# Causal depthwise convolution of the q/k columns: from diagonal-weight matmuls on TensorE to GpSimd and VectorE

## The chip, the cores and the metric

The program runs on all 8 cores of one Trainium2 chip, one sequence of the batch on each core; the cores do not talk to each other. The metric is the device time in microseconds of the slowest core. The engines of a core are called PE (TensorE, matrix products into the eight PSUM banks), ACT (ScalarE), DVE (VectorE), POOL (GpSimd) and SP (SyncE, which here only issues DMAs). Each engine works through its own instructions in program order; engines wait for each other on semaphores.

## The reference

```
x = x + 1/2 * SwiGLU(RMSNorm(x));  h = RMSNorm(x);  z = h @ w_in           # 8192 x 1024 per core, z has 2568 columns
qk = silu(causal_depthwise_conv(z[..., 1024:1536], conv_w, conv_b))        # 4 taps, 512 channels
q  = qk[..., :256];  k = qk[..., 256:] * 64 ** -0.5                         # 4 heads of 64
gates i, f (8 columns), v and o (512 columns each): chunkwise mLSTM -> y_b
u * (W_s LayerNorm(v) + b) of gelu(z[..., :1024]) -> y_a
x = x + concat(y_a, y_b) @ w_out;  x = x + 1/2 * SwiGLU(RMSNorm(x));  out = RMSNorm(x)
```

The convolution gives channel c at token t the value cb[c] + the sum over k of cw[k, c] * z[t - 3 + k, c], with zeros ahead of the first token.

## The kernel before

The 8192 tokens go through in 16 tiles of NT = 512 tokens. A tile passes, one after the other, through a first feed-forward block (`ffn`), the mixer (`mixer`), a second feed-forward block, and the final norm. Weights lie in HBM in bf16 blocks (made from the f32 inputs by casting DMAs that POOL issues, nearly all of them before and during tile 0) and are read again for every tile into a ring of four buffers (`ring`); `prefetch` keeps two blocks ahead. Every operation is recorded by `S.add(engine, fn, reads, writes)`; an engine's order is the order of these calls, and every wait follows from the names in `reads` and `writes`. A wait on the own engine is made as well where one instruction of ACT, DVE or POOL reads what the one before it wrote.

The mixer of a tile begins with `gates` (8 gate columns, their logarithms and cumulative sums on PE). Then come, in this order:

- `qk_proj(j)` for j = 0 to 3, of 128 channels each, with the channels on the partitions and the 512 tokens along the free axis. PE makes z in PSUM bank j % 2 by 8 matmuls (L623); ACT copies it to `zq[:, j, 3:515]` (L627), whose first three columns hold the last three tokens of the tile before; PE makes the convolution in bank 2 + j % 2 by 4 matmuls (L631) with 128 x 128 diagonal weights `dgw`, each on `zq` shifted by one more token; POOL copies the last three tokens to the front (L634); ACT applies Silu with the bias `cb` (L637 and L640 for q, the two halves of the partitions into two planes of `qz`; L644 for k, into `qkT`).
- `vm_proj(c)` for c = 0 to 3, of 128 tokens each: 8 matmuls into bank 2 + c % 2 (L660), which DVE scales into `vaug` (L663). The third, vm_proj(2), takes the bank of the first and so waits for that DVE instruction.
- `u_proj(g)` (L674, Gelu on ACT L677), `vs_proj(c)` (L684, ACT L689 and L691), `ln_stats`, `k_tr(c)` (transposes of `qkT`, L650, ACT L653), `o_proj(jo)` (L739, L742).
- the chunk stages `e_a`, `sgu_chunk`, `e_b`, `e_b2`, `e_c`, and the output projection with w_out (L902, added to x by L906).

In tile 0 each of these steps is followed by one or two pairs of casting DMAs on POOL's queue (`drain_conv`), for the weights of the second feed-forward block.

Of the kernel before, what the change touches and what calls it, by code (L numbers as in the profile page):

```python
# [7 lines left out]
BF16 = mybir.dt.bfloat16  # L8
AF = mybir.ActivationFunctionType
ALU = mybir.AluOpType  # L10
# [6 lines left out]
NT = 512  # L17
# [127 lines left out]
def build_program(T, stop_after=9, skip=0, mstop=99, estop=99, debug=False):  # L145
# [3 lines left out]
    S = Sched()  # L149
# [31 lines left out]
    def sb(name, shape, dt=F32):  # L181
        return nc.alloc_sbuf_tensor(name, list(shape), dt).ap()
# [11 lines left out]
    ssq = sb("ssq", [128, 16])  # L194
    rstd = sb("rstd", [128, 16])
    gcol = sb("gcol", [128, 3, 8])
    zq = sb("zq", [128, 4, NT + 4], BF16)
    dgw = sb("dgw", [128, 16, 128], BF16)
    qkT = sb("qkT", [128, 4, NT], BF16)
    ktok = sb("ktok", [128, NCH, 256], BF16)  # L200
    qz = sb("qz", [128, 4, NT], BF16)
# [14 lines left out]
    identf = sb("identf", [128, 128])  # L216
# [10 lines left out]
    cw = sb("cw", [128, 4, 4])  # L227
    cb = sb("cb", [128, 4])
# [24 lines left out]
    psb = bank[0:6]  # L253
    psT = bankb[6]
    ps7 = bank[7]
    PS = lambda i: ("ps", i)
# [26 lines left out]
    def conv_in(b, c0):  # L283
# [4 lines left out]
          writes=XALL(0), dma=("xld", 0))  # L288
# [15 lines left out]
    for k in range(4):  # L304
# [9 lines left out]
          writes=("wsg32",), dma=("consts",), total=True)  # L314
    S.add("sp", lambda e: e.dma_start(out=biasB, in_=sgub_d.partition_broadcast(128)),
          writes=("biasB",), dma=("consts",), total=True)
# [29 lines left out]
    for g in range(0 if not (skip & 4) else 4, 4):  # L346
        S.add("pe", lambda e, g=g: e.transpose(out=psb[4][:, g * 128:(g + 1) * 128],
                                               in_=wsg32[:, g, :], identity=identf),
              reads=(XB1, "wsg32", "identf"), writes=(PS(4),))
    S.add("dve", lambda e: e.tensor_copy(out=WmT32, in_=psb[4].rearrange("p (g s) -> p g s", g=4)),  # L350
          reads=(PS(4),), writes=(XB1,))
    S.add("dve", lambda e: e.memset(WmT32[64:128, :, 0:64], 0.0), reads=(XB1,), writes=(XB1,))
    S.add("dve", lambda e: e.tensor_copy(out=WmT, in_=WmT32), reads=(XB1,), writes=("WmT",))
    for g in range(4):
        S.add("pe", lambda e, g=g: e.matmul(psb[5][:, g * 128:(g + 1) * 128], lhsT=onesf,
                                            rhs=WmT32[:, g, :], start=True, stop=True),
              reads=(XB1, "onesf"), writes=(PS(5),))
    for g in range(4):
        S.add("dve", lambda e, g=g: e.scalar_tensor_tensor(
            out=T2[:, g, :], in0=psb[5][:, g * 128:(g + 1) * 128], scalar=lnbc[:, g:g + 1],  # L360
            in1=biasB[:, g, :], op0=ALU.mult, op1=ALU.add),
            reads=(PS(5), "lnbc", XB1b, "biasB"), writes=("T2",))
    S.add("dve", lambda e: e.tensor_copy(out=lngB, in_=lngc.unsqueeze(2).to_broadcast([128, 4, 128])),
          reads=("lngc",), writes=("lngB",))
    for j in range(4):
        for k in range(4):
            S.add("dve", lambda e, j=j, k=k: e.tensor_scalar(out=dgw[:, j * 4 + k, :], in0=identf,
                                                             scalar1=cw[:, j, k:k + 1], scalar2=None, op0=ALU.mult),
                  reads=("identf", ("cw", k)), writes=("dgw",))

    def conv_gu_blocks(n, fps):
        for fp in fps:
# [207 lines left out]
    def mixer(i, pipe=None):  # L580
# [38 lines left out]
        def qk_proj(j, slot):  # L619
            RS = ("ring", slot)  # L620
            pz = psb[j % 2]
            for k in range(8):
                S.add("pe", lambda e, k=k: e.matmul(  # L623
                    pz, lhsT=ring[slot][:, k * 512 + j * 128:k * 512 + (j + 1) * 128], rhs=hT[:, k, :],
                    start=(k == 0), stop=(k == 7)), reads=(RS,) + HTALL, writes=(PS(j % 2),))
            ZQ = ("zq", j)
            S.add("act", lambda e: e.activation(out=zq[:, j, 3:NT + 3], in_=pz, func=AF.Copy),  # L627
                  reads=(PS(j % 2),), writes=(ZQ,))
            pc = psb[2 + j % 2]
            for tp in range(4):  # L630
                S.add("pe", lambda e, tp=tp: e.matmul(  # L631
                    pc, lhsT=dgw[:, j * 4 + tp, :], rhs=zq[:, j, tp:NT + tp],
                    start=(tp == 0), stop=(tp == 3)), reads=(ZQ, "dgw"), writes=(PS(2 + j % 2),))
            S.add("pool", lambda e: e.tensor_copy(out=zq[:, j, 0:3], in_=zq[:, j, NT:NT + 3]),  # L634
                  reads=(ZQ,), writes=(ZQ,))
            if j < 2:
                S.add("act", lambda e: e.activation(out=qz[0:64, 2 * j, :], in_=pc[0:64, :], func=AF.Silu,  # L637
                                                    bias=cb[0:64, j:j + 1]),
                      reads=(PS(2 + j % 2), "cb"), writes=(("qz", 2 * j),))
                S.add("act", lambda e: e.activation(out=qz[64:128, 2 * j + 1, :], in_=pc[64:128, :],  # L640
                                                    func=AF.Silu, bias=cb[64:128, j:j + 1]),
                      reads=(PS(2 + j % 2), "cb"), writes=(("qz", 2 * j + 1),))
            else:
                S.add("act", lambda e: e.activation(out=qkT[:, j, :], in_=pc, func=AF.Silu,  # L644
                                                    bias=cb[:, j:j + 1]),
                      reads=(PS(2 + j % 2), "cb"), writes=(("qkT", j),))

        def k_tr(c):
            for jj in range(2):
# [203 lines left out]
        for j in range(4):  # L853
            qk_proj(j, slot)
            drain_conv(1)
# [39 lines left out]
        for c in range(NCH):  # L895
            for dh in range(2):
# [4 lines left out]
                for m in range(8):  # L901
                    S.add("pe", lambda e, m=m, c=c, slot=slot, po=po: e.matmul(  # L902
                        po, lhsT=yT[:, m, c * 128:(c + 1) * 128], rhs=ring[slot][:, m * 512:(m + 1) * 512],
                        start=(m == 0), stop=(m == 7)),
                        reads=(RS, ("yTa", c)) + tuple(("yTb", c, hh) for hh in range(4)), writes=(PS(pi),))
                S.add("dve", lambda e, c=c, dh=dh, po=po: e.tensor_tensor(  # L906
                    out=xt[:, c, dh * 512:(dh + 1) * 512], in0=po, in1=xt[:, c, dh * 512:(dh + 1) * 512],
# [21 lines left out]
    if debug:  # L929
# [13 lines left out]
        for name, (ap, rres) in dumps.items():  # L943
            dd = nc.dram_tensor("dbg_" + name, list(ap.shape), ap.dtype, kind="ExternalOutput").ap()
            S.add("sp", lambda e, dd=dd, ap=ap: e.dma_start(out=dd, in_=ap), reads=tuple(rres),
                  writes=(("dbgd", name),), dma=("dbg",), total=True)
# [26 lines left out]
```

How the kernel before makes its waits and increments, by code:

```python
            def run(engname, handle):  # L103
                waited = {}
                for op in per_eng[engname]:
                    for d in op.deps:
                        if d.is_dma:
                            val = 16 * self.dma_counts[d.dma_key] if d.dma_total else d.dma_val
                            sem, key = dsem[d.dma_key], ("d", d.dma_key)
                        else:
                            sem, val, key = esem[d.eng], d.sigval, ("e", d.eng)
                        if waited.get(key, 0) < val:
                            handle.wait_ge(sem, val)
                            waited[key] = val
                    ins = op.fn(handle)
                    if op.is_dma:
                        ins.then_inc(dsem[op.dma_key], 16)
                    elif op.signal:
                        ins.then_inc(esem[op.eng], 1)
                if engname == "sp":
                    for k in final_waits:
                        handle.wait_ge(dsem[k], 16 * self.dma_counts[k])
```

## Time and profile before

| | |
|---|---|
| runs of the kernel | 6560.15 and 6936.48 us (median 6748.31) |
| profiled execution | 6570.73 us; the span of its slowest core (core 4) is 6569.1 us |
| spans of the eight cores | 6500.9 to 6569.1 us |
| mean granted TensorE clock | 0.879 to 0.884 of full speed |
| matmuls, and those of the convolution (L631) | 24844, of them 256 |
| share of the chain that ended last | PE 67%, ACT 8%, DVE 7%, issue 6%, DMA 5%, POOL 3% |

All views are of core 4. "Busy" of an engine is the time in which one of its instructions is under way. A PE group of 8 matmuls on 512 columns shows 1.89 us at the full granted clock, of which the last 0.16 us lies beside the start of the next group, so that groups follow each other every 1.73 us. A wait is the idle time of an engine ahead of an instruction, put down to whoever released it. The clock column of a table of windows is the granted TensorE clock: 1.00 is 2.4 GHz, 0.50 is 1.2 GHz.

### The profile page before, as it was taken

The numbers are of one execution on the slowest core, as the hardware profiler recorded it, in microseconds if no ns is written. First come the engines' busy times: TensorE is split into PE (matmuls) and PEld (weight loads), VectorE is DVE, ScalarE is ACT, GpSimd is POOL, SyncE is SP. The second block draws the span as 40 slices with busy tenths as digits, with TensorE's granted clock in tenths as the row PEclk, the third lists the DMA queues.
The fourth block names the chain that finished last, engine by engine and source line by source line (L and its number), as shares of the span: only waits on it lengthen the run. The fifth ranks groups of instructions, "written<-read, shape, count | busy, mean of one in ns | idle before, by whom it ended". The sixth has DMA issues, their size and how long they took to land.

```text
span 6569.1 us, 71332 instructions; the slowest of 8 cores (6500.9 to 6569.1 us)
## 1 busy us (share of the span) xinstructions
PE 5136.3 (78%) x24844; PEld 2409.7 (37%) x24844; DVE 1781.7 (27%) x3400; ACT 1597.8 (24%) x3425; POOL 335.9 (5%) x533
## 2 busy tenths in 40 slices
PE   0556969888696987969788696987969698796978
PEld 0223434334343443434334343443434344343433
DVE  0112222232222323322232222323322232332223
ACT  0022231222313222231222313222231322223132
POOL 2001010000101000010000101000010100001000
PEclk9977979889897998979889897998989799897989
DMA  9977414324242332414223241432324233232322
GB/s 112 182 100 145 163 63 157 112 88 144 89 169 75 127 131 104 153 65 155 112 88 144 89 181 63 164 114 93 144 88 168 76 131 128 106 151 76 135 109 88
DMA packets 170925, 785.85 MB, mean 120 GB/s; under 512 B 19792, under 2 KB 72528, under 8 KB 94800
## 3 DMA queue, kind: packets, MB, share of 16 engines
q1 hardware_dynamic: 110736, 739.34, 30.5%
q0 software_dynamic: 59840, 41.96, 6.3%
q8 instruction: 207, 3.39, 0.2%
q14 instruction: 142, 1.16, 0.1%
HBM read 789.66 MB, written 75.51 MB: 132 GB/s over the span
## 4 chain that ended last, share of the span: by engine, by line
PE 67%; ACT 8%; DVE 7%; issue 6%; DMA 5%; POOL 3%; another core or an unknown queue 2%; SPq 1%; DVEq 0%; ACTq 0%; POOLq 0%
PE bank L545 18%; PE bank L550 17%; PE bank L565 17%; DMA ring<-wsc 5%; PE bank L902 3%; PE bank L623 2%; PE bank L739 2%; PE bank L660 2%; PE bank L684 2%; PE bank L498 1%; ACT tmpA L726 1%; PE bank L674 1%; DVE Rst L774 1%; PE bank L631 1%
## 5 line engine op out<-in xcount | busy, mean ns | idle before, releaser
L545 PE MATMUL bank<-hT,ring 128*128 128x512 bf16 x5632 | 1410.1, 396 | 233.9 <-DMA ring<-wsc 185.6
L550 PE MATMUL bank<-hT,ring 128*128 128x512 bf16 x5632 | 1361.6, 385 | 0.0
L565 PE MATMUL bank<-wdb,actb 128*128 128x512 bf16 x5632 | 1238.6, 379 | 0.0
L557 DVE TENSOR_TENSOR actb<-sgs,bank 128x512 bf16<-128x512 f32 x704 | 484.1, 688 | 2261.0 <-PE bank L550 2207.9
L555 ACT ACTIVATE sgs<-bank 128x512 f32<-128x512 f32 x704 | 420.3, 597 | 2625.1 <-PE bank L545 2624.7
L545 PEld LDWEIGHTS bank<-hT,ring 128*128 128x128 bf16 x5632 | 562.9, 101 | 947.0 <-issue 328.4
L550 PEld LDWEIGHTS bank<-hT,ring 128*128 128x128 bf16 x5632 | 562.0, 100 | 701.9 <-issue 65.7
L565 PEld LDWEIGHTS bank<-wdb,actb 128*128 128x128 bf16 x5632 | 547.6, 98 | 646.5
L571 DVE SCALAR_TENSOR_TENSOR xb<-bank,xb 128x512 f32<-128x512 f32 x512 | 353.6, 691 | 650.0 <-PE bank L565 648.7
L477 ACT ACTIVATE junk<-xb 128x1024 bf16<-128x1024 f32 x256 | 269.6, 1053 | 681.6 <-DVE xb L571 275.4
L791 PE MATMUL bank<-vaug,wTt 128*128 128x129 bf16 x256 | 61.0, 294 | 391.8 <-ACT hn L832 391.8
L902 PE MATMUL bank<-ring,yT 128*128 128x512 bf16 x1024 | 265.5, 422 | 0.0
L634 POOL COPY zq<-zq 128x3 bf16<-128x3 bf16 x64 | 12.0, 188 | 4882.4 <-PE bank L631 4882.4
L498 PE MATMUL bank<-ident,htok 128*128 128x128 bf16 x1536 | 127.9, 231 | 166.8 <-DVE htok L488 162.2
L501 DVE TENSOR_TENSOR hT<-bank,gcol 128x1024 bf16<-128x1024 bf16 x192 | 234.2, 1220 | 64.4 <-PE bank L498 62.2
L722 PE MATMUL bank<-WmT,vhat 128*128 128x128 bf16 x256 | 36.6, 292 | 228.1 <-POOL vhat L718 228.1
L498 PEld LDWEIGHTS bank<-ident,htok 128*128 128x128 bf16 x1536 | 100.2, 103 | 230.1 <-issue 219.2
L791 PEld LDWEIGHTS bank<-vaug,wTt 128*128 128x128 bf16 x256 | 32.3, 130 | 414.8 <-issue 414.8
L774 DVE SCALAR_TENSOR_TENSOR Rst<-Rst,dcol,bank 64x129 f32<-64x129 f32 x256 | 89.3, 349 | 340.4 <-POOL Sbf L767 314.8
L623 PE MATMUL bank<-hT,ring 128*128 128x512 bf16 x512 | 159.1, 468 | 0.0
L902 PEld LDWEIGHTS bank<-ring,yT 128*128 128x128 bf16 x1024 | 108.3, 108 | 136.8 <-issue 48.1
L832 ACT ACTIVATE hn<-bank,sc 128x128 bf16<-128x128 f32 x256 | 94.0, 367 | 237.2 <-DVE sc L825 217.2
(130 smaller groups left out, 3315.9 us busy)
## 6 DMA issues: line engine op xcount, KB each, us to landing
ring<-wsc SPq DMA_DIRECT2D x464, 1024.0 KB, 5.9
wdb<-wdsc SPq DMA_DIRECT2D x64, 1536.0 KB, 8.1
wdb<-wdsc SPq DMA_DIRECT2D x64, 1280.0 KB, 10.7
xb<-x SPq DMA_DIRECT2D x16, 2048.0 KB, 18.6
out<-xb SPq DMA_DIRECT2D x16, 2048.0 KB, 7.7
wsc<-ffn_w_gate POOLq DMA_DIRECT2D x22, 512.0 KB, 58.6
wsc<-ffn_w_up POOLq DMA_DIRECT2D x22, 512.0 KB, 64.1
wdsc<-ffn_w_down POOLq DMA_DIRECT2D x4, 1536.0 KB, 71.0
```

The source lines that it names most:

```text
L477: S.add("act", lambda e: e.activation(out=junk, in_=xt[:, c, :], func=AF.Square, accum_out=ssq[:, col:col + 1]), reads=(X,), writes=("junk ...
L498: S.add("pe", lambda e, k=k: e.transpose(out=pt[:, k * 128:(k + 1) * 128], in_=hb[:, k * 128:(k + 1) * 128], identity=ident), reads=(HB, " ...
L501: S.add("dve", lambda e: e.tensor_tensor(out=hT[:, :, c * 128:(c + 1) * 128], in0=pt.rearrange("p (k t) -> p k t", k=8), in1=gcol[:, gi, : ...
L545: S.add("pe", lambda e, k=k, slot=slot, f2=f2, pg=pg: e.matmul(pg, lhsT=ring[slot][:, k * 256 + f2 * 128:k * 256 + f2 * 128 + 128], rhs=hT ...
L550: S.add("pe", lambda e, k=k, slot=slot, f2=f2, pu=pu: e.matmul(pu, lhsT=ring[slot][:, 2048 + k * 256 + f2 * 128:2048 + k * 256 + f2 * 128 ...
L555: S.add("act", lambda e, pg=pg, sg=sg: e.activation(out=sg, in_=pg, func=AF.Silu), reads=(PS(f0 % 2),), writes=(("sgs", f0 % 2),))
L557: S.add("dve", lambda e, pu=pu, sg=sg, fp=fp: e.tensor_tensor(out=actb[:, fp, :], in0=sg, in1=pu, op=ALU.mult), reads=(PS(2 + f0 % 2), ("s ...
L565: S.add("pe", lambda e, fp=fp, c=c, dh=dh, po=po: e.matmul(po, lhsT=actb[:, fp, c * 128:(c + 1) * 128], rhs=wdb[:, fp, dh * 512:(dh + 1) * ...
L571: S.add("dve", lambda e, c=c, dh=dh, po=po: e.scalar_tensor_tensor(out=xt[:, c, dh * 512:(dh + 1) * 512], in0=po, scalar=0.5, in1=xt[:, c, ...
L623: S.add("pe", lambda e, k=k: e.matmul(pz, lhsT=ring[slot][:, k * 512 + j * 128:k * 512 + (j + 1) * 128], rhs=hT[:, k, :], start=(k == 0), ...
L774: S.add("dve", lambda e, h=h, j=j, p0=p0: e.scalar_tensor_tensor(out=Rst[p0:p0 + 64, j, 0:129], in0=Rst[p0:p0 + 64, j, 0:129], scalar=dcol ...
L902: S.add("pe", lambda e, m=m, c=c, slot=slot, po=po: e.matmul(po, lhsT=yT[:, m, c * 128:(c + 1) * 128], rhs=ring[slot][:, m * 512:(m + 1) * ...
```

## The change

The diagonal weights and the four matmuls of each `qk_proj` go. After ACT's copy to `zq`, which is now f32, POOL makes the first tap and adds the bias in one instruction into an f32 buffer `cacc` (two of them, by j % 2); DVE adds the other three taps, each with one instruction that reads `zq` and `cacc` and writes `cacc`; ACT applies Silu from `cacc` in place of the PSUM bank, with no bias. The program order of everything else stays.

```diff
--- before.py
+++ after.py
@@ -194,8 +194,8 @@
     ssq = sb("ssq", [128, 16])
     rstd = sb("rstd", [128, 16])
     gcol = sb("gcol", [128, 3, 8])
-    zq = sb("zq", [128, 4, NT + 4], BF16)
-    dgw = sb("dgw", [128, 16, 128], BF16)
+    zq = sb("zq", [128, 4, NT + 3])
+    cacc = [sb("cacc%d" % i, [128, NT]) for i in range(2)]
     qkT = sb("qkT", [128, 4, NT], BF16)
     ktok = sb("ktok", [128, NCH, 256], BF16)
     qz = sb("qz", [128, 4, NT], BF16)
@@ -362,11 +362,6 @@
             reads=(PS(5), "lnbc", XB1b, "biasB"), writes=("T2",))
     S.add("dve", lambda e: e.tensor_copy(out=lngB, in_=lngc.unsqueeze(2).to_broadcast([128, 4, 128])),
           reads=("lngc",), writes=("lngB",))
-    for j in range(4):
-        for k in range(4):
-            S.add("dve", lambda e, j=j, k=k: e.tensor_scalar(out=dgw[:, j * 4 + k, :], in0=identf,
-                                                             scalar1=cw[:, j, k:k + 1], scalar2=None, op0=ALU.mult),
-                  reads=("identf", ("cw", k)), writes=("dgw",))
 
     def conv_gu_blocks(n, fps):
         for fp in fps:
@@ -626,24 +621,25 @@
             ZQ = ("zq", j)
             S.add("act", lambda e: e.activation(out=zq[:, j, 3:NT + 3], in_=pz, func=AF.Copy),
                   reads=(PS(j % 2),), writes=(ZQ,))
-            pc = psb[2 + j % 2]
-            for tp in range(4):
-                S.add("pe", lambda e, tp=tp: e.matmul(
-                    pc, lhsT=dgw[:, j * 4 + tp, :], rhs=zq[:, j, tp:NT + tp],
-                    start=(tp == 0), stop=(tp == 3)), reads=(ZQ, "dgw"), writes=(PS(2 + j % 2),))
+            ca = cacc[j % 2]
+            CA = ("cacc", j % 2)
+            S.add("pool", lambda e: e.tensor_scalar(
+                out=ca, in0=zq[:, j, 0:NT], scalar1=cw[:, j, 0:1], scalar2=cb[:, j:j + 1],
+                op0=ALU.mult, op1=ALU.add), reads=(ZQ, ("cw", 0), "cb"), writes=(CA,))
+            for tp in range(1, 4):
+                S.add("dve", lambda e, tp=tp: e.scalar_tensor_tensor(
+                    out=ca, in0=zq[:, j, tp:NT + tp], scalar=cw[:, j, tp:tp + 1], in1=ca,
+                    op0=ALU.mult, op1=ALU.add), reads=(ZQ, ("cw", tp), CA), writes=(CA,))
             S.add("pool", lambda e: e.tensor_copy(out=zq[:, j, 0:3], in_=zq[:, j, NT:NT + 3]),
                   reads=(ZQ,), writes=(ZQ,))
             if j < 2:
-                S.add("act", lambda e: e.activation(out=qz[0:64, 2 * j, :], in_=pc[0:64, :], func=AF.Silu,
-                                                    bias=cb[0:64, j:j + 1]),
-                      reads=(PS(2 + j % 2), "cb"), writes=(("qz", 2 * j),))
-                S.add("act", lambda e: e.activation(out=qz[64:128, 2 * j + 1, :], in_=pc[64:128, :],
-                                                    func=AF.Silu, bias=cb[64:128, j:j + 1]),
-                      reads=(PS(2 + j % 2), "cb"), writes=(("qz", 2 * j + 1),))
+                S.add("act", lambda e: e.activation(out=qz[0:64, 2 * j, :], in_=ca[0:64, :], func=AF.Silu),
+                      reads=(CA,), writes=(("qz", 2 * j),))
+                S.add("act", lambda e: e.activation(out=qz[64:128, 2 * j + 1, :], in_=ca[64:128, :],
+                                                    func=AF.Silu), reads=(CA,), writes=(("qz", 2 * j + 1),))
             else:
-                S.add("act", lambda e: e.activation(out=qkT[:, j, :], in_=pc, func=AF.Silu,
-                                                    bias=cb[:, j:j + 1]),
-                      reads=(PS(2 + j % 2), "cb"), writes=(("qkT", j),))
+                S.add("act", lambda e: e.activation(out=qkT[:, j, :], in_=ca, func=AF.Silu),
+                      reads=(CA,), writes=(("qkT", j),))
 
         def k_tr(c):
             for jj in range(2):
```

In these listings a row is an instruction or several alike, with the semaphores it waits for in brackets; `bank` is a PSUM bank, `ring` a weight block. Line numbers are those of the kernel before or of the changed one. First PE's own order, from the last gate matmul to the second bank wait of `vm_proj`, before:

```order
L605 MATMUL bank<-lt,selB 128x2
L623 MATMUL bank<-hT,ring 128x512 [waits d_31]
L623 MATMUL bank<-hT,ring 128x512 x7
L631 MATMUL bank<-zq,dgw 128x512 [waits s_act]
L631 MATMUL bank<-zq,dgw 128x512 x3
L623 MATMUL bank<-hT,ring 128x512 x8
...
L660 MATMUL bank<-ring,hT 128x512 [waits s_act]
L660 MATMUL bank<-ring,hT 128x512 x7
L660 MATMUL bank<-ring,hT 128x512 [waits s_dve]
```

The same place on PE in the changed kernel, where L618 is the projection of q and k and L656 that of v:

```order
L600 MATMUL bank<-lt,selB 128x2
L618 MATMUL bank<-hT,ring 128x512 [waits d_31]
L618 MATMUL bank<-hT,ring 128x512 x15
L618 MATMUL bank<-hT,ring 128x512 [waits s_act]
L618 MATMUL bank<-hT,ring 128x512 x7
L618 MATMUL bank<-hT,ring 128x512 [waits s_act]
L618 MATMUL bank<-hT,ring 128x512 x7
L656 MATMUL bank<-ring,hT 128x512 [waits d_26]
L656 MATMUL bank<-ring,hT 128x512 x15
L656 MATMUL bank<-ring,hT 128x512 [waits s_dve]
L656 MATMUL bank<-ring,hT 128x512 x7
```

The convolution matmuls and their four waits for ACT are gone; two waits for ACT stand ahead of the third and fourth projection, and the wait for DVE ahead of the third `vm_proj` has stayed.

DVE's order from the gates to the statistics of the gating branch, before:

```order
L609 TENSOR_TENSOR t1t<-bank,gts 128x16 [waits s_pe,s_dve]
L663 TENSOR_TENSOR vaug<-bank,kap 128x4x128 [waits s_pe,s_act,s_pool]
L663 TENSOR_TENSOR vaug<-bank,kap 128x4x128 [waits s_pe] x3
L699 TENSOR_SCALAR mu_t<-st 128x4 [waits s_act]
```

And in the changed kernel:

```order
L604 TENSOR_TENSOR t1t<-bank,gts 128x16 [waits s_pe,s_dve]
L630 SCALAR_TENSOR_TENSOR cacc<-zq,cw,cacc 128x512 [waits s_act,s_pool]
L630 SCALAR_TENSOR_TENSOR cacc<-zq,cw,cacc 128x512 [waits s_dve] x2
L630 SCALAR_TENSOR_TENSOR cacc<-zq,cw,cacc 128x512 [waits s_act,s_pool]
L630 SCALAR_TENSOR_TENSOR cacc<-zq,cw,cacc 128x512 [waits s_dve] x2
L630 SCALAR_TENSOR_TENSOR cacc<-zq,cw,cacc 128x512 [waits s_act,s_pool]
L630 SCALAR_TENSOR_TENSOR cacc<-zq,cw,cacc 128x512 [waits s_dve] x2
L630 SCALAR_TENSOR_TENSOR cacc<-zq,cw,cacc 128x512 [waits s_act,s_pool]
L630 SCALAR_TENSOR_TENSOR cacc<-zq,cw,cacc 128x512 [waits s_dve] x2
L659 TENSOR_TENSOR vaug<-bank,kap 128x4x128 [waits s_pe] x4
```

Twelve instructions stand now ahead of the four that empty the banks of `vm_proj`.

ACT's order in the four `qk_proj` of the changed kernel (L622 is the copy to `zq`, L636, L638 and L641 are the Silus):

```order
L622 ACTIVATE zq<-bank 128x512 [waits s_pe,s_pool]
L636 ACTIVATE qz<-cacc 64x512 [waits s_dve,s_pool]
L638 ACTIVATE qz<-cacc 64x512
L622 ACTIVATE zq<-bank 128x512 [waits s_pe]
L636 ACTIVATE qz<-cacc 64x512 [waits s_dve]
L638 ACTIVATE qz<-cacc 64x512
L622 ACTIVATE zq<-bank 128x512 [waits s_pe]
L641 ACTIVATE qkT<-cacc 128x512 [waits s_dve]
L622 ACTIVATE zq<-bank 128x512 [waits s_pe]
L641 ACTIVATE qkT<-cacc 128x512 [waits s_dve]
```

The order of copies and Silus is that of before; the Silus wait for DVE where they waited for PE.

## Rows read from the trace of the kernel before

**Rows 1.** The page: busy time of the engines; chain that ended last.
```profile
PE 5136.3 (78%) x24844; PEld 2409.7 (37%) x24844; DVE 1781.7 (27%) x3400; ACT 1597.8 (24%) x3425; POOL 335.9 (5%) x533
...
PE 67%; ACT 8%; DVE 7%; issue 6%; DMA 5%; POOL 3%; another core or an unknown queue 2%; SPq 1%; DVEq 0%; ACTq 0%; POOLq 0%
```

**Rows 2.** Timeline of PE, tile 7: start, us, work, idle before and releaser.
```profile
3205.19 3.57 PE L623 MATMUL bank<-hT,ring 128*128 128x512 bf16 x8
3209.61 1.87 PE L631 MATMUL bank<-zq,dgw 128*128 128x512 bf16 x4 [0.84 <-ACT zq L627]
...
3223.38 7.07 PE L660 MATMUL bank<-ring,hT 128*128 128x512 bf16 x32
3230.29 3.62 PE L674 MATMUL bank<-hT,ring 128*128 128x512 bf16 x16
```

**Rows 3.** Timeline of PE, tile 8: first projection and first vm_proj.
```profile
3597.07 3.16 PE L623 MATMUL bank<-hT,ring 128*128 128x512 bf16 x8
...
3613.74 2.53 PE L660 MATMUL bank<-ring,hT 128*128 128x512 bf16 x11
```

**Rows 4.** Timeline of ACT, tile 7.
```profile
3208.86 0.60 ACT L627 ACTIVATE zq<-bank 128x512 bf16<-128x512 f32 x1 [2.38 <-PE bank L623]
3211.55 1.28 ACT L637 ACT_TABLE_LOAD   x1 [2.09 <-PE bank L631]
...
3233.61 1.08 ACT L677 ACTIVATE ug<-bank 128x512 bf16<-128x512 f32 x2
```

**Rows 5.** Timeline of DVE, tile 7.
```profile
3225.45 0.69 DVE L663 TENSOR_TENSOR vaug<-bank,kap 128x512 bf16<-128x512 f32 x1 [19.77 <-PE bank L660]
...
3261.26 0.80 DVE L774 SCALAR_TENSOR_TENSOR Rst<-Rst,dcol,bank 64x129 f32<-64x129 f32 x2
```

**Rows 6.** Groups by line and form, whole span: busy us, mean ns.
```profile
L511 DVE SCALAR_TENSOR_TENSOR xb<-xb,rstd,gfin 128x1024 f32<-128x1024 f32 x64 | 82.2, 1285 | 7.7 <-DVE rstd L509 0.5
...
L774 DVE SCALAR_TENSOR_TENSOR Rst<-Rst,dcol,bank 64x129 f32<-64x129 f32 x256 | 89.3, 349 | 340.4 <-POOL Sbf L767 314.8 <-DVE Rst L774 11.9
L729 POOL TENSOR_TENSOR tmpB<-tmpA,T 128x512 f32<-128x512 f32 x64 | 80.7, 1261 | 312.9 <-ACT tmpA L726 312.9
...
L718 POOL TENSOR_SCALAR vhat<-vgs,rs_t,nmr_t 128x512 bf16<-128x512 f32 x64 | 49.1, 767 | 0.0
...
L691 ACT ACTIVATE junk<-vgs 128x512 bf16<-128x512 f32 x64 | 40.3, 629 | 6.1 <-ACT vgs L689 0.4
...
L363 DVE COPY lngB<-lngc 128x512 f32<-128x512 f32 x1 | 0.4, 415 | 0.0
```

**Rows 7.** Windows, tile 7: length, busy of each engine, clock, DMA share, GB/s.
```profile
3190.00:3192.00 2.00, 0.52 (x9) 0.35 (x7) 1.82 (x2) 1.03 (x2) 0.00 (x0) 1.00 0.00 0
3192.00:3194.00 2.00, 0.00 (x0) 0.00 (x0) 0.92 (x3) 0.41 (x3) 0.00 (x0) 0.87 0.01 4
3194.00:3196.00 2.00, 1.01 (x8) 0.78 (x8) 0.83 (x1) 0.00 (x0) 0.00 (x0) 0.50 0.00 0
```

**Rows 8.** Timeline of PE: restarts after a wait, tiles 2 and 5.
```profile
1122.01 3.35 PE L545 MATMUL bank<-hT,ring 128*128 128x512 bf16 x8 [6.30 <-DMA ring<-wsc]
1125.20 1.89 PE L550 MATMUL bank<-hT,ring 128*128 128x512 bf16 x8
...
2300.06 3.57 PE L545 MATMUL bank<-hT,ring 128*128 128x512 bf16 x8 [6.59 <-DMA ring<-wsc]
2303.43 3.18 PE L550 MATMUL bank<-hT,ring 128*128 128x512 bf16 x8
```

**Rows 9.** POOL and PE in tile 0: casting DMAs, and who waits.
```profile
497.83 0.87 POOL L264 DMA_DIRECT2D wsc<-ffn_w_gate  x1 [89.36 <-issue]
...
510.25 0.58 PE L722 MATMUL bank<-WmT,vhat 128*128 128x128 bf16 x4 [74.58 <-POOL vhat L718]
```

**Rows 10.** Waits of PE after tile 0: us in total, times, longest.
```profile
PE bank L545 <- DMA ring<-wsc: 55.6, 14, 6.7
```

## The prediction

> **What bounds the kernel now.** I read the page first. PE is busy for 78% of the span and carries 67% of the chain that ended last; DVE stands at 27% and POOL at 5% [rows 1]. That invites the change, but it is an average over stages, so the timeline of one mixer decides. From tile 1 on the tiles are alike (390 us apart), and I take tile 7, at 3205 us.
>
> In its q/k stretch the engines take turns: 8 projection matmuls, ACT's copy, 0.84 us of idle PE, 4 convolution matmuls, and so on; the first vm_proj starts 18.19 us after the first projection [rows 2]. In tile 8, where the clock rose earlier, it is 16.67 us [rows 3]. The 13 tiles in which both starts can be read lie between 16.67 and 18.33, mean 17.6. DVE has nothing to do there for 19.77 us and then empties the first vm_proj bank at once, at 3225.45 [rows 5], before PE wants that bank again: the 32 vm_proj matmuls run without a gap [rows 2]. ACT's copy starts 0.10 us after PE's last matmul and PE follows ACT 0.15 us after its end [rows 2, 4]; I use 0.13 us for each hand-over.
>
> **What goes.** Per tile 16 matmuls and four waits of 0.84 us. All of it is on the path: 16 matmuls at 0.216 us at the full clock (1.73 us per 8) and 4 x 0.84 make 6.8 us, more where the clock is at 1.2 GHz. The 16 diagonal builds at the start of the program go too; PE stands there for weights anyway, so I give them nothing.
>
> **What comes: one chain over four engines.** For each j: ACT copy 0.60 [rows 4]; POOL one-input f32 instruction with two per-partition scalars 0.77, the form of L718 [rows 6]; DVE three instructions; ACT Silu. For DVE's instruction (two f32 inputs from SBUF, per-partition scalar, 512 columns) there is no row of that size, but two of that kind: L774 with 129 columns takes 0.349 us and L511 with 1024 takes 1.285 us [rows 6]. That is 1.046 ns per column, and 0.75 us at 512. Bounds: 0.415 us, the f32 copy of that size [rows 6], and 1.285 us. I take 0.75. Each of the three waits for the one before it; two L774 together show 0.80 us, so 0.10 lies between [rows 5], and the three make 2.45 us. POOL's bounds are 0.77 and the two-input 1.261 us [rows 6]; the first is the same form.
>
> Up to the Silu, j costs 0.60 + 0.13 + 0.77 + 0.13 + 2.45 + 0.13 = 4.21 us. The Silu from SBUF is put at 0.63 us like L691 [rows 6]; two in a row on ACT start some 0.12 us before the other has ended (two Gelus in 1.08 us [rows 4]), so two Silus and the next copy add 1.02 us, a single one 0.51. The first also waits for its table load of 1.28 us, which starts only once its input is there [rows 4].
>
> ACT is in order: copy j+1 stands behind Silu j, and Silu j waits for DVE. So the four chains do not overlap. From copy 0 to copy 3: 3 x 4.21 + 1.28 + 1.02 + 1.02 + 0.51 = 16.5 us. From copy 3 to the end of DVE's last tap: 0.60 + 0.13 + 0.77 + 0.13 + 2.45 = 4.1 us.
>
> **Where it meets PE.** PE itself gets through quickly: the third and fourth projection need only copies 0 and 1, and two vm_proj have free banks. The third needs DVE to have emptied the first, and that instruction now stands behind all twelve taps, as the order listing shows. It starts after tap 12, takes 0.69, and 0.13 later PE goes on: 16.5 + 4.1 + 0.82 = 21.4 us after copy 0 began. Copy 0 begins 3.67 us after the first projection in tile 7 [rows 2, 4], 3.6 on the mean; in all 25.0 us. Before, the third vm_proj began 17.6 + 16 x 0.216 = 21.05 us after it. So this point comes **3.9 us later** per tile. PE, which will have finished its second vm_proj some 16 us after the start, then has about 9 us of idle time.
>
> **The clock.** In tile 7 PE stopped at about 3190.5 us; the granted clock fell from 2.4 to 1.2 GHz within 3192 to 3194, before PE had started again [rows 7]. An idle time of 9 us is over twice as long, so the third vm_proj will start at 1.2 GHz. What that costs I take from PE's restarts after waits for weights: 8 matmuls show 3.35 us instead of 1.89, then 1.89 again, a loss of 1.46 us; the dearest show 3.57 and 3.18, a loss of about 2.9 [rows 8]. Ten such restarts in tiles 1 to 11, after 2.8 to 6.8 us of idle, lose 1.4 to 2.9, mean 2.25 us. I add **2.25 us**; bounds 0 and 3.4 (16 matmuls all at 1.2 GHz).
>
> The Trainium skill (TensorE: Matmul & The Clock Gate, The HAM clock gate) has the array start at half rate after an idle spell and return to full rate once it has been kept busy. By it the gap that this change opens costs clock beside the waiting. The restarts in this trace agree, with their 1.4 to 2.9 us.
>
> **The sum.** 6.15 us per tile. Nothing behind takes it back: u_proj follows in order, and the rest of the mixer is a chain of its own. Tile 0 is the exception: there PE waits 74.58 us for POOL, which cannot issue its casting DMAs until 497.83 us [rows 9]; that wait belongs to the DMA backlog, and a delay of 6 us ahead of it vanishes. 15 x 6.15 = 92 us. The profiled execution took 6570.73 us, so I forecast 6663 us, 1.4% slower. The two runs shown are 6560.15 and 6936.48; my number stands against the first and the profiled one, and not against their median of 6748.31, which one long run pulls up. A measurement of this kernel can tell about 2% from no change, 131 us; the forecast is within that.
>
> **A rule against the change.** L511 reads two f32 tensors from SBUF and takes 1.285 us for 1024 columns [rows 6]. The Trainium skill (Vector Engine (DVE) Microarchitecture Reference, Points that are easy to get wrong) states that such an instruction with two non-bf16 SBUF sources runs at half the throughput. By it L511 would already be at its halved rate and so would be my 0.75 us, or the rule does not hold for this form; either way the measured row decides. The same page (Measured stream behaviour on trn2) gives a slower rate for f32 streams that start on an odd word; no row here shows that, and taps 1 and 3 or 2 will start so.
>
> **Rivals.**
> 1. *Taps at half rate.* Price as if 512 columns took L511's 1.285 us: 12 x 0.535 = 6.4 us more per tile, 15 x 12.6 = 188 us, 6759 us, 2.9% slower. For it: no tap of this size is in the trace. Against: L511, the same form, does 1024 columns in that time. The rule just named would give it if a tap ran at half L511's rate. 0.06.
> 2. *A longer chain than costed*, by 1 to 5 us per tile: odd starts at DVE, POOL nearer its two-input 1.26 us (4 x 0.49 = 2.0 us), longer hand-overs (13 of them on the path). 6680 to 6740 us. It passes 2% from 8.7 us per tile, that is 2.6 us more than my sum, or 0.97 us per tap. 0.22, half of it beyond 2%.
> 3. *Part of it is taken back.* PE waits 55.6 us after tile 0 for weight blocks [rows 10]; if a later mixer let these arrive in time, or if the clock loss did not come, 34 to 56 us would fall away: 6607 to 6630 us. Against: those waits lie in the first feed-forward block, behind x loads that follow the end of a tile. 0.10.
> 4. *Not slower, or faster.* If the vector chain stayed hidden, PE would run the 48 matmuls up to the third vm_proj in about 10.4 us plus 2.25 for the clock, 8.4 us less than 21.05: 15 x 8.4 = 126 us, 6445 us. It decides by the chain: it gives no loss once 21.4 falls by 3.9 us, which wants taps of 0.43 us. That is the time of a one-input copy [rows 6], and the order of DVE's queue keeps the bank behind the taps. 0.04.
> The forecast itself has 0.58.
>
> **Numbers.** Range: from 6600 us (case 3, or a sum of 2 us per tile) to 6750 us (nearly case 1), which leaves out most of cases 1 and 4 and the top of case 2. Slower by over 2%: all of case 1, half of case 2 and a little of the forecast's own spread, 0.19. Faster by over 2%: 0.02. Within 2%: 0.79.
>
> **What would show it.** 768 tap instructions on DVE with a mean near 750 ns and 64 x 4 on POOL near 770 ns; a wait of PE ahead of the third vm_proj on DVE `vaug`, near 9 us, in 16 tiles; a second, of about 3 us, ahead of the fourth projection on ACT `zq`; 8 to 16 matmuls at 1.2 GHz after the long one; 25 us from the first projection to the third vm_proj; tile 0's later wait for POOL shorter by as much as its mixer is late. I am wrong if the taps are far from 0.75 us, if ACT gets past the Silus without waiting for DVE, or if the tile-to-tile distance grows by less than 3 or more than 9 us.

## The result

The changed kernel is slower. In over half of the runs of either kernel the cores of one die (four of the eight cores) or of both ran at a lower granted clock and the run took some per cent longer (medians over all runs: 7236.19 us changed, 7039.96 before), and the times, ratios and mean spans below leave such runs or dies out. What remains is 6649.73 to 6717.46 us for the changed kernel (five runs) and 6551.45 to 6593.4 us for the kernel before (three runs). The ratio, from four of the five and the three, is 1.0185, with a 95% interval of 1.0104 to 1.0267. The profiled execution took 6714.43 us, against 6570.73. "Mean span" below is the median, over dies, of the mean span of a die's four cores: 6542 us before (22 dies, in runs beside x1 to x4; within 10 us of that on the two other chips used), **6629 us** changed (17 dies), 87 us more.

The page of the changed kernel, busy time and chain:

```profile
PE 5120.2 (76%) x24588; PEld 2398.9 (36%) x24588; DVE 1917.0 (29%) x3576; ACT 1593.7 (24%) x3425; POOL 385.1 (6%) x597
...
PE 64%; DVE 9%; ACT 7%; issue 7%; DMA 5%; POOL 3%; another core or an unknown queue 2%; SPq 1%; DVEq 0%; ACTq 0%; POOLq 0%
```

Beside [rows 1]: PE has its 256 matmuls less but only 16 us less busy time, DVE has 135 us more, and the chain holds less PE and more DVE. PE now waits where it worked before. The waits of PE show where (slowest core, core 5; us in total, times, longest):

```profile
PE bank L540 <- DMA ring<-wsc: 237.2, 19, 111.8
PE bank L718 <- POOL vhat L714: 204.7, 29, 66.4
PE bank L493 <- DVE htok L483: 155.5, 89, 3.3
PE bank L656 <- DVE vaug L659: 126.2, 16, 9.3
...
PE bank L618 <- ACT zq L622: 53.0, 16, 4.0
```

The wait for `vaug` is new, once per tile. That for `zq` took the place of four short ones per tile. The timeline of PE in tile 7, which answers to [rows 2]:

```profile
3249.60 7.77 PE L618 MATMUL bank<-hT,ring 128*128 128x512 bf16 x24
3260.82 3.07 PE L618 MATMUL bank<-hT,ring 128*128 128x512 bf16 x8 [3.45 <-ACT zq L622]
3263.68 4.16 PE L656 MATMUL bank<-ring,hT 128*128 128x512 bf16 x16
3275.16 5.22 PE L656 MATMUL bank<-ring,hT 128*128 128x512 bf16 x16 [7.31 <-DVE vaug L659]
3280.21 3.62 PE L670 MATMUL bank<-hT,ring 128*128 128x512 bf16 x16
```

Three projections run at once, the fourth waits for copy 1, two vm_proj follow, and then PE stands 7.31 us until DVE has emptied the first bank. The third vm_proj starts 25.56 us after the first projection, and its 16 matmuls take 5.05 us until the next group begins instead of 3.45. DVE and ACT in the same tile (DVE first), beside [rows 5] and [rows 4]:

```profile
3254.92 2.47 DVE L630 SCALAR_TENSOR_TENSOR cacc<-zq,cw,cacc 128x512 f32<-128x512 f32 x3 [4.84 <-POOL cacc L626]
3261.72 2.46 DVE L630 SCALAR_TENSOR_TENSOR cacc<-zq,cw,cacc 128x512 f32<-128x512 f32 x3 [4.33 <-POOL cacc L626]
3267.23 2.46 DVE L630 SCALAR_TENSOR_TENSOR cacc<-zq,cw,cacc 128x512 f32<-128x512 f32 x3 [3.04 <-POOL cacc L626]
3271.95 2.46 DVE L630 SCALAR_TENSOR_TENSOR cacc<-zq,cw,cacc 128x512 f32<-128x512 f32 x3 [2.25 <-POOL cacc L626]
3274.33 1.28 DVE L659 TENSOR_TENSOR vaug<-bank,kap 128x512 bf16<-128x512 f32 x2
```

```profile
3253.27 0.60 ACT L622 ACTIVATE zq<-bank 128x512 f32<-128x512 f32 x1 [2.38 <-PE bank L618]
3257.48 1.28 ACT L636 ACT_TABLE_LOAD   x1 [3.61 <-DVE cacc L630]
3258.77 0.63 ACT L636 ACTIVATE qz<-cacc 64x512 bf16<-64x512 f32 x1
3259.43 0.63 ACT L638 ACTIVATE qz<-cacc 64x512 bf16<-64x512 f32 x1
3260.08 0.60 ACT L622 ACTIVATE zq<-bank 128x512 f32<-128x512 f32 x1
```

Each of the two engines waits for the other: DVE is idle 2.25 to 4.84 us ahead of each group of taps, ACT 3.6 us ahead of the Silu of each j, while copy 1, whose input PE had ready, stands behind Silu 0. That DVE is busy for only 29% of the span does not help, because its instructions here form one chain with those of the other engines.

The granted clock in the long wait and after it (windows of tile 7: length, busy of PE, PEld, DVE, ACT, POOL, clock, DMA share, GB/s), beside [rows 7]:

```profile
3268.00:3270.00 2.00, 0.00 (x0) 0.00 (x0) 1.50 (x2) 0.21 (x1) 0.17 (x1) 1.00 0.03 12
3270.00:3272.00 2.00, 0.00 (x0) 0.00 (x0) 0.05 (x1) 0.90 (x2) 0.78 (x2) 0.90 0.00 0
3272.00:3274.00 2.00, 0.00 (x0) 0.00 (x0) 1.79 (x3) 0.00 (x0) 0.00 (x0) 0.50 0.00 0
3274.00:3276.00 2.00, 0.84 (x3) 0.32 (x4) 1.61 (x3) 0.63 (x1) 0.59 (x3) 0.50 0.00 0
3276.00:3278.00 2.00, 2.00 (x6) 0.73 (x5) 0.00 (x0) 0.00 (x0) 0.00 (x0) 0.50 0.03 8
3278.00:3280.00 2.00, 2.00 (x10) 0.84 (x9) 0.69 (x1) 0.00 (x0) 0.20 (x1) 0.89 0.00 0
```

It falls to 1.2 GHz in the wait and is back at 2.4 GHz some 3 us after PE has started again.

Two distances within a tile serve as the measure in all that follows, both from the first projection matmul: to the **third vm_proj**, and to the **first u_proj**, as means over tiles 1 to 15. They are hardly touched by where weights arrive late elsewhere. The table takes them from the six cores whose traces have every record of these matmuls. On cores 0 and 6 of every profile the record of the first projection matmul is missing, and the same distances read up to 0.4 us shorter there; several expectations below quote such shorter readings (24.2, 25.2, 16.4 us).

### The profile page after: what moved, and what is told of

Its sections match the earlier page's. It is cut to its first block, busy times and chain, and to the rows that moved or that the text cites. A ratio compares the mean times of both kernels' runs of the same rounds, so it can differ in the third digit from the quotient of the medians.

```text
span 6712.8 us, 71329 instructions; the slowest of 8 cores (6609.8 to 6712.8 us)
## 1 busy us (share of the span) xinstructions
PE 5120.2 (76%) x24588; PEld 2398.9 (36%) x24588; DVE 1917.0 (29%) x3576; ACT 1593.7 (24%) x3425; POOL 385.1 (6%) x597
## 4 chain that ended last, share of the span: by engine, by line
PE 64%; DVE 9%; ACT 7%; issue 7%; DMA 5%; POOL 3%; another core or an unknown queue 2%; SPq 1%; DVEq 0%; ACTq 0%; POOLq 0%
PE bank L540 17%; PE bank L545 17%; PE bank L560 16%; DMA ring<-wsc 5%; PE bank L898 3%; PE bank L735 2%; DVE cacc L630 2%; PE bank L680 2%; PE bank L493 1%; ACT tmpA L722 1%; PE bank L656 1%; PE bank L670 1%; DVE Rst L770 1%; DVE htok L483 1%
## 5 line engine op out<-in xcount | busy, mean ns | idle before, releaser
L626 POOL TENSOR_SCALAR cacc<-zq,cw,cb 128x512 f32<-128x512 f32 x64 | 49.2, 768 | 4820.1 <-ACT zq L622 4820.1
L656 PE MATMUL bank<-ring,hT 128*128 128x512 bf16 x512 | 152.5, 465 | 126.2 <-DVE vaug L659 126.2
L630 DVE SCALAR_TENSOR_TENSOR cacc<-zq,cw,cacc 128x512 f32<-128x512 f32 x192 | 144.3, 751 | 246.9 <-POOL cacc L626 232.7
L618 PE MATMUL bank<-hT,ring 128*128 128x512 bf16 x512 | 169.2, 504 | 53.0 <-ACT zq L622 53.0
## 6 DMA issues: line engine op xcount, KB each, us to landing
wdb<-wdsc SPq DMA_DIRECT2D x64, 1280.0 KB, 12.5
```

The costliest lines, as they stand in the source:

```text
L630: S.add("dve", lambda e, tp=tp: e.scalar_tensor_tensor(out=ca, in0=zq[:, j, tp:NT + tp], scalar=cw[:, j, tp:tp + 1], in1=ca, op0=ALU.mult, ...
L656: S.add("pe", lambda e, k=k: e.matmul(pz, lhsT=hT[:, k, c * 128:(c + 1) * 128], rhs=ring[slot][:, k * 512:(k + 1) * 512], start=(k == 0), ...
```

## The experiments

| kernel | third vm_proj, us | first u_proj, us | mean span, us (dies) | ratio to before |
|---|---|---|---|---|
| before | 21.1 to 21.4 | 24.5 to 24.8 | 6542 (22) | |
| changed | 25.6 | 30.8 to 31.0 | 6629 (17) | 1.0185 (1.0104 to 1.0267) |
| copies first (x8) | 16.7 to 16.8 | 22.6 to 22.9 | 6506 (8) | |
| interleaved (x2) | 12.8 to 12.9 | 16.9 to 17.0 | 6411 (7) | 0.9758 (0.9729 to 0.9787) |
| one DVE tap (x3) | 18.7 | 23.6 to 23.8 | 6516 (17) | 0.9942 (0.9908 to 0.9977) |
| extra matmuls (x4) | 25.8 to 25.9 | 29.2 to 29.3 | 6611 (3) | |
| reordered matmuls (x9) | 16.9 to 17.2 | 20.4 to 20.7 | 6468 (12) | 0.9850 (0.9807 to 0.9892) |
| first tap on DVE (x6) | 24.4 | 30.1 to 30.2 | 6605 (3) | |
| one tap twice (x7) | 29.0 | 34.2 to 34.4 | 6676 (3) | |

The ranges are those of different cores. The kernels of x1 and x8, of x2 and x10, and of x5 and x9 are the same; the table has the run of each pair named in it. The row of x4 is from cores 4, 5 and 7.

**Turn-taking or load (x1, x8).** The same instructions in another order (the edit is abridged, and the comments are added here):

```diff
         for j in range(4):
             qk_proj(j, slot)
-            drain_conv(1)        # and, inside qk_proj: first tap, three taps, tail copy, Silu of this j
+        for j in range(4):
+            conv_tap0(j)         # POOL; four cacc buffers instead of two
+            drain_conv(1)
+        for j in range(4):
+            conv_taps(j)         # DVE, 3 instructions
+            conv_silu(j)         # ACT
+        for j in range(4):
+            conv_tail(j)         # POOL
```

> The changed kernel with the four projections and ACT's four copies to zq first, then POOL's four first taps, then DVE's twelve taps with the Silus behind them, four cacc buffers instead of two, POOL's tail copies last. The work is the same, instruction for instruction; only the order is another. Theory A (the cost is the turn-taking: copy j+1 stands behind Silu j, which waits for DVE): the chain up to the third vm_proj becomes copy, first tap, 12 DVE taps of 0.82 us, vaug: 3.6 + 1.6 + 9.9 + 0.8 = about 16 us after the first projection instead of 25.6, the first u_proj starts near 20 us instead of 30.7, and the whole is about 16 x 10 = 160 us faster than the changed kernel, some 0.5 to 1% faster than the kernel before. Rival B (12 more DVE instructions cost what they take, wherever they stand, or they slow down other engines): the u_proj start stays within 2 us of 30.7 and the time within 0.5% of the changed kernel, 1.5 to 2% slower than before.

Measured: third vm_proj at 16.9 to 17.0 us (expected 16), first u_proj at 22.0 to 22.3 us (expected 20, against 30.8 to 31.0 changed); the expectation below quotes only the tiles that ran at the full granted clock. One run took 6592.44 us. DVE made the same twelve taps. Rival B falls: it had the first u_proj within 2 us of the old place. The work by itself does not cost this time, its place in the turns does. The edit also goes from two `cacc` buffers to four, which the new order needs, and no run separates the two; in the changed kernel copy j+1 stands behind Silu j already, so two buffers should not have held anything up, but that is argued and not measured. The kernel was run once more for its time:

> The kernel with the copies first once more, for its time in undisturbed runs. In its first run the third vm_proj began 16.5 to 17.3 us after the first projection and the first u_proj at 22.7 to 23.3 us in the tiles at full granted clock, 1.3 us before the kernel before and 7.8 before the changed one. Theory A: 15 x 1.3 = 20 us faster than before, 0.3%, and 1.9% faster than the changed kernel: even with before to the measurement.

Measured: 6525.2 and 6555.1 us in two runs; mean span 6506 us, 123 us below the changed kernel and 36 below before. There is no interval for its ratio, and with 6592.44 us of x1 its runs lie on both sides of the fastest of before. PE in tile 7 of core 1:

```profile
3146.40 6.28 PE L671 MATMUL bank<-ring,hT 128*128 128x512 bf16 x16 [3.61 <-DVE vaug L674]
3152.51 3.62 PE L685 MATMUL bank<-hT,ring 128*128 128x512 bf16 x16
```

A wait of 3.5 to 4.4 us (by tile) was left, and the 16 matmuls behind it take 6.0 us on the mean instead of 3.45. That loss of clock, 2.5 us, is what I had not counted.

**Closing the gap (x2, x10).** As x1, but the taps of j = 2 and 3 stand behind the first two `vm_proj` (abridged):

```diff
+        for j in range(2):
+            conv_taps(j)
+            conv_silu(j)
         slot = next_block(BLK_VM)
         prefetch(2)
         for c in range(NCH):
             vm_proj(c, slot)
+            if c < 2:
+                conv_taps(2 + c)
+                conv_silu(2 + c)
+                conv_tail(2 * c)
+                conv_tail(2 * c + 1)
             drain_conv(1)
```

> As the kernel with the copies first, but DVE empties the first vm_proj bank after six taps, the second after nine, then makes the last three. Theory A: the third vm_proj finds its bank free at about 13 us, the gap of PE closes, and with it the clock loss; the first u_proj starts 16 to 19 us after the first projection instead of 30.7 (changed) and 24.2 to 24.6 (before). 16 x 6 to 8 us less than before: about 6440 to 6480 us, 1.3 to 2% faster than before, 3 to 3.5% faster than the changed kernel. Rival B: as slow as the changed kernel.

Measured: 6429.81 and 6436.5 us, ratio 0.9758 (0.9729 to 0.9787): **faster than both kernels**, by 2.4% than before and by 3.3% (mean spans) to 4% (the two ratios) than the changed one. That is more than the 1.3 to 2% I had expected against before. The third vm_proj starts 12.8 to 12.9 us after the first projection (expected about 13). PE and DVE in tile 7 of core 0, where one record each of the projections and of the third vm_proj is missing, so that x23 stands for the first three vm_proj and x8 for the fourth:

```profile
3140.47 8.60 PE L618 MATMUL bank<-hT,ring 128*128 128x512 bf16 x31 [0.24 <-issue]
3148.91 5.34 PE L671 MATMUL bank<-ring,hT 128*128 128x512 bf16 x23
3154.72 1.89 PE L671 MATMUL bank<-ring,hT 128*128 128x512 bf16 x8 [0.46 <-DVE vaug L674]
3156.44 3.62 PE L685 MATMUL bank<-hT,ring 128*128 128x512 bf16 x16
```

```profile
3145.42 5.49 DVE L638 SCALAR_TENSOR_TENSOR cacc<-zq,cw,cacc 128x512 f32<-128x512 f32 x6 [4.83 <-POOL cacc L629]
3150.91 0.69 DVE L674 TENSOR_TENSOR vaug<-bank,kap 128x512 bf16<-128x512 f32 x1
3151.52 2.46 DVE L638 SCALAR_TENSOR_TENSOR cacc<-zq,cw,cacc 128x512 f32<-128x512 f32 x3
3153.89 0.68 DVE L674 TENSOR_TENSOR vaug<-bank,kap 128x512 bf16<-128x512 f32 x1
```

DVE has emptied the first bank (3151.60) some 0.8 us before the third vm_proj starts without a wait (3148.91 + 16 x 0.216 = 3152.4), and the only wait is one of 0.46 us ahead of the fourth. Here the vector engines do hide the convolution. The second run of this kernel was on another chip, beside x9:

> The interleaved kernel on the same chip: first u_proj 16.4 to 16.9 us after the first projection, 3.7 us per tile less than the reordered matmuls, so 15 x 3.7 = 56 us or 0.9% faster than those, and 1.9 to 2.4% faster than before.

Measured: first u_proj at 16.95 us on core 1, mean span 6409 us (two dies; first run 6411). There is no ratio from this run, so of the 0.9% against the reordered matmuls only the mean spans speak: 6409 against 6468 us, 59 us.

**The slope of the chain (x3, x7).** Both change only the number of DVE instructions per j; x3 leaves two of the four taps out, x7 counts the last one double:

```diff
-            for tp in range(1, 4):
+            for tp in range(1, 2):        # x3
+            for tp in (1, 2, 3, 3):       # x7
```

> The changed kernel with only one of the three DVE taps: two of the four taps of the convolution are left out. Theory A: each missing tap takes 0.86 us off the chain, 8 per tile, 6.8 us; the third vm_proj starts at 18.7 us instead of 25.6 after the first projection, PE's wait ahead of it falls from 7.3 to 9.3 us to about 1 to 3, and as the clock then stays up another 1.8 us goes: first u_proj near 22.3 us, about 16 x 8.5 = 135 us less than the changed kernel, near 6560 us and even with the kernel before. Rival C (the loss is PE's idle time of any length, or lies in the waits for weight blocks of the feed-forward): the u_proj start moves by less than 4 us.

> The changed kernel with the last tap made twice (so that it counts double): four DVE instructions per j instead of three. Theory A: 0.85 us more in each of the four chains, the third vm_proj at 25.3 + 3.4 = 28.7 to 29.0 us, the first u_proj near 34 us; 16 x 3.4 = 54 us more than the changed kernel, about 2.7% slower than before. Rival C (idle time of PE counts only once, by the clock): u_proj start moves by under 1 us.

Measured: third vm_proj at 18.7 us with one tap, 25.6 with three, 29.0 with four. Eight instructions less took 6.9 us off, four more put 3.4 us on: 0.86 us each both times, as a chain of instructions of 0.75 us with 0.10 between them gives. Nothing else gives way in between, so all twelve are on the path. The mean span follows, 6516, 6629, 6676 us. In x3 the first u_proj came at 23.6 to 23.8 instead of 22.3 us: the wait ahead of the third vm_proj was 3.87 us in most tiles (expected 1 to 3) and still cost clock, which I had expected to stay up. Both kernels compute another convolution; they serve for the time alone. PE in tile 7 of x3, core 0:

```profile
3192.82 3.62 PE L656 MATMUL bank<-ring,hT 128*128 128x512 bf16 x16
3200.30 0.70 PE L656 MATMUL bank<-ring,hT 128*128 128x512 bf16 x2 [3.87 <-DVE vaug L659]
3201.22 4.38 PE L656 MATMUL bank<-ring,hT 128*128 128x512 bf16 x13 [0.22 <-issue]
3205.44 3.62 PE L670 MATMUL bank<-hT,ring 128*128 128x512 bf16 x16
```

The 16 matmuls behind that wait take 5.14 us instead of 3.45. So a wait half as long as that of the changed kernel lost as much clock, 1.7 us.

**The clock's part alone (x4).** The 36 is a constant in the kernel; the rest is as it stands there:

```diff
             vm_proj(c, slot)
+            if c == 1:
+                for r in range(36):
+                    S.add("pe", lambda e, slot=slot: e.matmul(
+                        psb[4], lhsT=hT[:, 0, 0:128], rhs=ring[slot][:, 0:512],
+                        start=True, stop=True), reads=(("ring", slot), ("hT", 0)), writes=(PS(4),))
```

> The changed kernel with 36 extra matmuls of 512 columns (7.8 us at 2.4 GHz), whose result nobody reads, behind the second vm_proj, where PE else waits. They measure the clock's part alone. Theory A: the third vm_proj starts at the same 25.6 us, but at 2.4 GHz: 16 matmuls take 3.45 us instead of 5.05 to 5.6, and the first u_proj starts near 29 us instead of 30.7, 16 x 1.7 = 27 us less in all (0.4%). Rival D (the clock loss is not there or is regained later): 30.7 us, no change or slower.

PE in tile 7 of core 5; L859 are the extra matmuls:

```profile
3204.74 3.62 PE L657 MATMUL bank<-ring,hT 128*128 128x512 bf16 x16
3208.19 7.93 PE L859 MATMUL bank<-ring,hT 128*128 128x512 bf16 x36
3216.02 3.61 PE L657 MATMUL bank<-ring,hT 128*128 128x512 bf16 x16
3219.47 3.62 PE L671 MATMUL bank<-hT,ring 128*128 128x512 bf16 x16
```

In this tile the third vm_proj starts 25.55 us after the first projection, as without them, and the 16 matmuls from there to u_proj take 3.45 us, in every tile: the loss is gone. First u_proj at 29.2 to 29.3 us, 1.5 us earlier. The clock's part is a little larger than that, 1.8 us per tile, because in most tiles the extra matmuls run past the end of the wait and put the third vm_proj off by 0.3 us (mean 25.8 to 25.9). The mean spans of the three dies, 6600 to 6667 us, are too far apart to show 27 us.

**The first tap on DVE (x6).**

```diff
-            S.add("pool", lambda e: e.tensor_scalar(
+            S.add("dve", lambda e: e.tensor_scalar(
```

> The changed kernel with the first tap (one input, two per-partition scalars) on DVE instead of POOL. Theory A: POOL's 0.77 us and one hand-over of 0.13 leave each of the four chains and a DVE instruction of 0.42 to 0.6 us comes: 0.3 to 0.5 us less per j, the third vm_proj 1.2 to 2 us earlier than 25.2 to 25.6 us after the first projection, the first u_proj near 29 us; 20 to 30 us less in all. Rival B (DVE's load is the cost): with 16 instructions instead of 12 on DVE it gets later, 26 to 27 us.

Measured: third vm_proj at 24.4 us, 1.2 us earlier; DVE's instruction took 0.546 us where POOL's took 0.768. With 16 instructions instead of 12, DVE is done earlier. That is the low end of what I expected, and it is against rival B. The first u_proj came only 0.7 us earlier, at 30.1 to 30.2 us where I had expected 29, because the matmuls behind the wait lost 2.3 us here and not 1.8. One run took 6645.26 us.

**The order or the engine (x5, x9).** The kernel before, with its convolution matmuls, in the new order (abridged, comment added here; the four groups need banks 2 to 5 where two banks did before):

```diff
         for j in range(4):
             qk_proj(j, slot)
+        for j in range(4):
+            conv_pe(j)           # the four matmuls and the Silus as before, but into bank 2 + j
             drain_conv(1)
```

> The kernel before, convolution on TensorE as it was, with only the order changed: the four projections with ACT's copies first, then the four groups of convolution matmuls, into banks 2 to 5 instead of 2 and 3. It asks how much of the interleaved kernel's gain belongs to the order and how much to the engine. Theory A (order first): PE's four waits of 0.84 us and what the Silus cost it go, 80 matmuls up to the first u_proj take 17.3 us and the clock about 2.2: 19.5 us instead of 24.2 to 24.6, so 4.8 us per tile and 70 to 75 us in all, 1.1% faster than before; the interleaved kernel (16.4 to 16.8 us) stays 3 us per tile ahead of it, which is the 16 matmuls. Rival E (the gain is the engine's: the matmuls have to leave PE): no faster than before by more than 0.3%.

> The kernel before in the new order, once more, beside the interleaved one on the same chip, to set the share of the order against that of the engine. In its first run the first u_proj began 20.4 us after the first projection (before: 24.2 to 24.6), so theory A has it 15 x 3.9 = 58 us faster than before, 0.9%.

Measured: first u_proj at 20.4 to 20.5 us in the first run (cores 4, 5 and 7) and 20.4 to 20.7 in the second (expected 19.5 at first), ratio 0.9850 (0.9807 to 0.9892) in the second run, 75 us off the mean span where 58 were expected. In the first run the mean span was 6496 us (six dies, another chip), so the size is known to some 30 us only. PE in tile 7 of core 1 in the second run, L634 being the convolution:

```profile
3163.07 9.29 PE L623 MATMUL bank<-hT,ring 128*128 128x512 bf16 x32
3172.19 3.63 PE L634 MATMUL bank<-zq,dgw 128*128 128x512 bf16 x16
3176.20 7.07 PE L663 MATMUL bank<-ring,hT 128*128 128x512 bf16 x32 [0.38 <-ACT qz L643]
```

Rival E falls: with the matmuls kept on TensorE, the order alone moves the first u_proj by 4.2 of the 7.7 us that x2 moves it, somewhat over half. From it to x2, the engine's share, go 3.5 us per tile, and 3.45 us are the 16 matmuls.

## Why the prediction came out as it did

What failed is the level, not the difference. The forecast of 6663 us and the range of 6600 to 6750 us took 6570.73 us as the time of a run and put the long one of the two runs shown, 6936.48 us, at nothing, as the one that "pulls up" the median. Of the ten runs of the kernel before that stand beside the result, seven took 6936 us or more; the medians are 7039.96 us before and 7236.19 us changed, 486 us over the top of the range. Two runs 5.7% apart gave no reason to call either the exception, and the range should have been told for both. Why so many runs are long no run here shows.

The direction and the mechanism held, and so did the difference: the forecast of 1.4% slower lies within the measured 1.04 to 2.67%. That the sum came out so close is luck in part, since two of its terms were off by half a microsecond in opposite directions.

- *The chain.* Taps 0.75 us: 0.751. POOL's tap 0.77: 0.768. Silu 0.63: 0.630. The price of the tap was partly luck in its source: L774, called "of that kind", reads one of its inputs from a PSUM bank and not from SBUF. From copy 0 to the third vm_proj 21.4 us: 21.9 in tile 7. Copy 0 to 1 took 6.81 instead of 6.51 us and 1 to 2 took 5.51 instead of 5.23; the other pieces held to 0.1 us. The 0.3 us each are the two Silus on 64 partitions: I let them overlap by 0.12 us as two Gelus do [rows 4], and they stand 0.66 us apart.
- *Where it meets PE.* Third vm_proj 3.9 us later: 4.2 to 4.6, core against the same core. Wait ahead of it near 9 us: 6.3 to 9.3, mean 7.6.
- *The clock.* 2.25 us per tile: 1.8, both by the 16 matmuls behind the wait and by x4. Somewhat too high, and it made up for the chain being too short. The rule of the Trainium skill (TensorE: Matmul & The Clock Gate, The HAM clock gate), that an idle spell leaves the array at half rate until it has been kept busy again, agrees with x4, where the extra matmuls removed the loss.
- *The sum.* 6.15 us per tile: 6.0 to 6.4 by core, mean 6.2 (first u_proj). Up to the output projection it is 6.3 to 6.8 us. The mean span grew by 87 us where 92 were forecast. The profiled execution grew by 144 us; 46 us of it are the waits under rival 3.
- *The counts.* "768 tap instructions on DVE and 64 x 4 on POOL" was miscounted: 16 tiles of 12 and of 4 make 192 and 64, as the trace has it. The sum had used twelve per tile and is not touched.
- *Tile-to-tile distance.* It was to grow by 3 to 9 us. On cores 0 to 3 and 6 it grew by 6.1 to 6.8 us, on cores 4, 5 and 7 by 9.0, 12.5 and 9.8 us, where the waits for weights grew most. By that sign the prediction is wrong on cores 5 and 7.
- *Tile 0.* Its wait for POOL was to shrink by what the mixer is late. Core against the same core, it changed by anything from 8.6 us less (core 6) to 9.4 us more (core 7). Not settled.
- *Rival 1* (taps at half of L511's rate) is out: 0.751 us, all 192 between 0.750 and 0.754. The taps and L511 have one rate; the rule of the Trainium skill (Vector Engine (DVE) Microarchitecture Reference, Points that are easy to get wrong) would give that too if both were halved already, and no row here has a faster form to compare. Nor did the slower rate for odd starts (same page, Measured stream behaviour on trn2) show; the page has its figure for both sources starting so, and here only `zq` does.
- *Rival 3* (part of it taken back by late weights) is out, rather the other way. After tile 0 the waits for weight blocks were 55.6 us on core 4 before and 101.4 us on core 5 after; on core 0 they went from 29.5 to 34.6 us, and they grew on every core. That goes with the slowest core showing 1.85% where the mean span shows 1.3%. Why some cores wait more was not tested.
- *Rival 4* (no loss) decided as it said, by the place of the bank drain in DVE's queue. x2 is that rival made true: 2.4% faster, the third vm_proj at 12.8 to 12.9 us where it said 10.4 + 2.25. Its condition was too easy: a chain shorter by 3.9 us would have left a wait, and x3 shows that a wait of 3.87 us still costs 1.7 us of clock.

## What to carry to other kernels

Moving work from a busy engine to idle ones gains only if the new chain is taken out of turn: look at what stands behind the new waits in each in-order queue, above all copies that free or fill PSUM. Here the same instructions cost 1.85% in one order and gained 2.4% in another, and somewhat over half of that gain was to be had with the old engine. Price the new chain link by link from rows of the trace, add what the clock loses in the new gap, and only then look at busy shares.

## What the runs showed of the hardware that was not expected

- DVE with two f32 inputs from SBUF and a per-partition scalar took 0.751 us at 512 columns and, in L511, 1.285 us at 1024 [rows 6], which is 1.04 ns per column. L774's 0.349 us at 129, with one input in PSUM, lies on nearly the same line. A row of `zq` is 515 words long, so that taps started on even and on odd words; all took 0.750 to 0.754 us.
- POOL's one-input instruction took 0.768 us writing f32 and 0.767 writing bf16 [rows 6]; the same instruction took 0.546 us on DVE.
- ACT instructions on 64 partitions (0.63 us) stood 0.66 us apart, and so did a copy behind one; a copy behind the Silu on 128 partitions started 0.53 us after it.
- The length of a wait alone did not set what it cost in clock: waits of 6.3 to 9.3 us in the changed kernel cost 1.8 us on the mean, waits of 3.87 us in x3 1.7 us, waits of 3.5 to 4.4 us in x8 2.5 us, and those of 5.3 to 8.5 us in x6 2.3 us. The wait of 0.46 us in tile 7 of x2 cost none.
